# The router's turned tiles made inside the out projections, and the second layer's modulation finished earlier

**Trace summary.** The page is one execution under the profiler, slowest core; times in us unless marked ns, Lnnn a source line. Parts: engine busy times, 40 slices in busy tenths (PEclk is TensorE's granted clock), DMA queues, the critical chain, the costliest instruction groups (busy, mean ns, idle before and its releaser), DMA issues.

```text
span 2382.3 us, 32937 instructions
## 1 busy us (share of the span) xinstructions
PE 2112.3 (89%) x13760; PEld 1076.7 (45%) x13760; DVE 762.8 (32%) x1384; ACT 447.2 (19%) x1008; POOL 121.9 (5%) x119
## 2 busy tenths in 40 slices
PE   5998999818689849999999989999999399999997
PEld 3544666517685413333333334554674144444442
DVE  2143523588874341011011113000681511111113
ACT  2213421575321110000000012000561000000001
POOL 0000000030110000011111000000000000000000
PEclk9999999857679969999999999999999699999999
DMA  7219730132125339999999982210313399999996
GB/s 285 71 64 345 248 130 13 38 95 84 63 77 200 113 126 378 398 395 399 390 398 395 401 343 77 60 44 1 111 41 134 132 408 421 421 421 421 421 421 276
DMA packets 110618, 551.30 MB, mean 231 GB/s; under 512 B 13024, under 2 KB 25824, under 8 KB 61328
## 3 DMA queue, kind: packets, MB, share of 16 engines
q1 hardware_dynamic: 102512, 522.29, 55.6%
q0 software_dynamic: 7168, 23.83, 3.5%
q10 hardware_dynamic: 800, 3.15, 0.3%
HBM read 525.27 MB, written 22.38 MB: 230 GB/s over the span
## 4 chain that ended last, share of the span: by engine, by line
PE 75%; DMA 11%; DVE 9%; ACT 2%; issue 2%; SPq 0%; POOL 0%; DVEq 0%; POOLq 0%; ACTq 0%
PE ps L2104 22%; PE ps L2114 5%; DMA ring_sb<-expert_w_up 5%; PE ps L498 5%; PE ps L1789 3%; PE ps L901 3%; PE ps L2468 3%; PE ps L1821 2%; PE ps L2440 2%; PE ps L2449 2%; PE ps L2132 2%; DMA ring_sb<-ada_w 2%; PE ps L2151 2%; PE ps L900 2%; PE ps L244 2%
## 5 line engine op out<-in xcount | busy, mean ns | idle before, releaser
L2104 PE MATMUL ps<-work_sb 128*32 128x512 f32 (+1 forms) x2432 | 408.1, 593 | 9.6 <-ACT work_sb L2235 5.5
L2104 PE MATMUL ps<-ring_sb,work_sb 128*32 128x512 f32 (+1 forms) x2048 | 300.5, 599 | 16.6 <-DMA ring_sb<-expert_w_up 9.8
L2104 PEld LDWEIGHTS ps<-work_sb 128*32 128x32 f32 (+1 forms) x2432 | 123.0, 120 | 231.5 <-issue 224.2
L2104 PEld LDWEIGHTS ps<-ring_sb,work_sb 128*32 128x32 f32 (+1 forms) x2048 | 87.8, 118 | 204.3 <-issue 198.1
L2291 DVE TENSOR_TENSOR work_sb<-ps,work_sb 128x512 f32<-128x512 f32 x32 | 20.6, 687 | 437.1 <-PE ps L2114 329.8
L2225 ACT ACTIVATE work_sb<-ps 128x1024 f32<-128x1024 f32 x16 | 16.4, 1024 | 515.9 <-PE ps L2114 295.8
L498 PE MATMUL ps<-ring_sb,work_sb 128*128 128x512 f32 (+1 forms) x288 | 109.2, 541 | 0.9 <-DVE work_sb L390 0.9
L2114 PE MATMUL ps<-work_sb 128*32 128x512 f32 x768 | 100.7, 592 | 0.0
L2114 PE MATMUL ps<-ring_sb,work_sb 128*32 128x512 f32 x768 | 100.4, 593 | 0.0
L901 PE MATMUL ps<-work_sb,ring_sb 128*128 128x512 f32 x192 | 98.0, 592 | 0.0
L2310 DVE SCALAR_TENSOR_TENSOR work_sb<-ps,work_sb,gates_sb 128x1024 f32<-128x1024 f32 x16 | 20.5, 1284 | 232.9 <-PE ps L2114 124.8
(11 more groups left out here) (405 smaller groups left out, 2913.2 us busy)
## 6 DMA issues: line engine op xcount, KB each, us to landing
work_sb<-expert_w_down SPq DMA_DIRECT2D x88, 1024.0 KB, 17.4
work_sb<-expert_w_gate SPq DMA_DIRECT2D x64, 1024.0 KB, 9.5
ring_sb<-expert_w_gate SPq DMA_DIRECT2D x64, 1024.0 KB, 10.0
ring_sb<-expert_w_up SPq DMA_DIRECT2D x64, 1024.0 KB, 13.9
work_sb<-expert_w_up SPq DMA_DIRECT2D x56, 1024.0 KB, 14.6
ring_sb<-ada_w SPq DMA_DIRECT2D x96, 512.0 KB, 6.2
ring_sb<-expert_w_down SPq DMA_DIRECT2D x32, 1024.0 KB, 14.4
ring_sb<-wout SPq DMA_DIRECT2D x16, 512.0 KB, 6.5
```

The lines of the kernel that those rows point to most:

```text
L2104: mm = pe.matmul(ps[g:g + wide, bank + n, :], lat_src[:, k, g:g + wide], us[e][:, n * 512:(n + 1) * 512], start=(k == 0), stop=(k == KT - 1))
```

**Timings so far.**

| | before |
|---|---|
| median of 3 runs | 2386.52 us (2384.01 to 2393.23) |
| span of the profiled execution | 2382.3 us |
| PE busy | 2112.3 us (89%) |
| DVE busy | 762.8 us (32%) |
| ACT busy | 447.2 us (19%) |
| mean DMA rate over the span | 231 GB/s |

**Reference program.**

```python
# modulate(h, g, shift, scale) = rms_norm(h, g) * (1 + scale) + shift
...
for layer in range(DEPTH):
    mod_l = jnp.split((s_lat @ ada_w[layer] + ada_b[layer])[:, None, :], 6, axis=-1)
    mod_c = jnp.split((s_ctx @ ada_w[layer] + ada_b[layer])[:, None, :], 6, axis=-1)
    a_lat = modulate(h, ln1_g[layer], mod_l[0], mod_l[1])
    ...
    h = h + mod_l[2] * y_lat          # y_lat = mixer(...) @ w_out
    h = h + mod_l[5] * expert_choice_ffn(modulate(h, ln2_g[layer], mod_l[3], mod_l[4]), *moe)
    ...
def expert_choice_ffn(h, w_router, w_gate, w_up, w_down):
    aff = jax.nn.softmax((h @ w_router).astype(F32), axis=-1)
    gate, idx = lax.top_k(jnp.swapaxes(aff, 1, 2), cap)
    xs = jax.vmap(lambda hb, ib: hb[ib])(h, idx)
    hid = jax.nn.silu(einsum(xs, w_gate)) * einsum(xs, w_up)
    y = einsum(hid, w_down) * gate[..., None]
    return zeros.at[idx].add(y)
```

**Patch.** The second norm's stage is gone as a stage. For each finished tile of `H`, TensorE turns the raw rows (`RT`), multiplies them by router weights that already hold the norm gain and the modulation's scale (`WRM`), and turns the result back; the row's root and the modulation's shift (`CVEC`) are applied to the 16 logits of a token. These steps stand between the products of the out projection, on TensorE in `route_beside_pe` and on VectorE in the loop of `outproj_dve`. The scaled rows `XM` are still made, for the gather. The second layer's modulation is finished in the first out projection, and of its four gates the two of the latents are made in the first pick, out of the odd layer's start. The picked latent indices are signalled ahead of the other index arithmetic, and in layer 0 the first product of a pair waits for half of the turned tokens at a time. The diff, cut to its core:

```diff
-        def gate_bank(l, g):
-            return 6 - 2 * (g % 2) if l else 2 * g
+        def gates_of(l):
+            return [(0, 0), (0, 1), (1, 0), (1, 1)] if l == 0 else [(0, 0), (1, 0)]
+        def gate_at(l, w, v):
+            return GATE[:, w, v, :] if l == 0 else GATE[:, 0, w, :]
...
-                if l == 1 and g == 0:
-                    pe.wait_ge(h_add, BACK0)
-                if l == 1 and g == 1:
-                    pe.wait_ge(modT_ok, MODULATED["n1_1"] - 1)
-                if l == 1 and g > 1:
-                    pe.wait_ge(gate_ok, 4 + g - 1)
...
+                route_beside_pe(pe, 0, j)
+            route_end_pe(pe, 0)
...
+                route_beside_pe(pe, 1, j)
+            route_end_pe(pe, 1)
+        def outproj_dve(dve, l, u0, mm_sem, prod_sem, ok_sem, PROD, banks=(4, 5, 6, 7)):
+            tiles, base = routed_tiles(l), OP0 * l
             n = 2 * len(tiles)
-            for j in range(n + 1):
-                if j < n:
-                    tt, half = tiles[j // 2], j % 2
-                    if j < n - 1:
-                        dve.wait_ge(mm_sem, max(base - 1, 0) + j + 1)
-                    else:
-                        dve.wait_ge(w_free, u0 + KT)
-                    v = 1 if tt < CT else 0
-                    nc.vector.tensor_tensor(PROD[:, j % 4, :], ps[:, banks[j % 4], :], GATE[:, w, v, half * 512:half * 512 + 512],
-                                            ALU.mult).then_inc(ok_sem, 1)
-                if j >= 1:
-                    tt, half = tiles[(j - 1) // 2], (j - 1) % 2
-                    dve.wait_ge(ok_sem, base + j)
-                    if w == 0 and base == 0:
-                        dve.wait_ge(h_back if tt < CT else h_late, 16)
-                    hh = H[:, tt, half * 512:half * 512 + 512]
-                    nc.vector.tensor_tensor(hh, hh, PROD[:, (j - 1) % 4, :], ALU.add).then_inc(prod_sem, 1)
+            for j in range(n):
+                tt, half = tiles[j // 2], j % 2
+                if j < n - 1:
+                    dve.wait_ge(mm_sem, max(base - 1, 0) + j + 1)
+                else:
+                    dve.wait_ge(w_free, u0 + KT)
+                v = 1 if tt < CT else 0
+                nc.vector.tensor_tensor(PROD[:, j % 4, :], ps[:, banks[j % 4], :], gate_at(l, 0, v)[:, half * 512:half * 512 + 512],
+                                        ALU.mult).then_inc(ok_sem, 1)
+                dve.wait_ge(ok_sem, base + j + 1)
+                if l == 0:
+                    dve.wait_ge(h_back if tt < CT else h_late, 16)
+                hh = H[:, tt, half * 512:half * 512 + 512]
+                nc.vector.tensor_tensor(hh, hh, PROD[:, j % 4, :], ALU.add).then_inc(prod_sem, 1)
+                if j == 1 and l == 0:
+                    ada_finish_dve(dve, 1, (0, 1))
+                if j == 2:
+                    router_weights_dve(dve, l)
+                if j % 2 == 0 and j >= 4:
+                    route_sums_dve(dve, l, j // 2 - 2)
+                if j % 2 == 1 and j >= 5:
+                    route_logits_dve(dve, l, (j - 5) // 2)
+                if j % 2 == 1 and j >= 3:
+                    route_dve(dve, l, (j - 3) // 2)
+            last = len(tiles) - 1
+            route_sums_dve(dve, l, last - 1)
+            route_dve(dve, l, last)
+            route_logits_dve(dve, l, last - 1)
+            route_sums_dve(dve, l, last)
+            route_logits_dve(dve, l, last)
...
+        def routed_tiles(l):
+            return YORDER if l == 0 else list(range(CT, NT))
...
+        def route_turn_pe(pe, l, n):
+            tt = routed_tiles(l)[n]
+            pe.wait_ge(op_x, OP0 * l + 2 * n + 2)
+            if n == 0 and l == 0:
+                pe.wait_ge(modT_ok, 5)
+            if n > 0:
+                pe.wait_ge(rt_dve, NT * l + n)
+                pe.wait_ge(rt_act, NT * l + n)
+            for k in range(KT):
+                tr = pe.transpose(ps[:, TURN_BANKS[l][k // 4], k % 4 * P:(k % 4 + 1) * P], H[:, tt, cols(k)], IDENT)
+                if k % 4 == 3:
+                    tr.then_inc(rt_mm, 1)
...
+        def route_logits_pe(pe, l, n):
+            tt = routed_tiles(l)[n]
+            if n > 0:
+                pe.wait_ge(rl_ok, logits_ok(l, 2 * n + 1))
+            for half in range(2):
+                pe.wait_ge((rt_dve, rt_act)[half], NT * l + n + 1)
+                for j in range(4):
+                    k = 4 * half + j
+                    w = WRM[:, 1 if tt < CT else 0, k, :]
+                    w = bass.AP(w.tensor, w.offset, [w.ap[0], [1, 32]])
+                    mm = pe.matmul(ps[32 * j:32 * j + 32, LOGIT_BANK[l], 0:P], w, RT[:, k, :], start=(half == 0), stop=(half == 1))
+            mm.then_inc(rl_mm, 1)
+        def route_back_pe(pe, l, n):
+            pe.wait_ge(rl_ok, logits_ok(l, 2 * n + 3))
+            pe.transpose(ps[:, BACK_BANK[l], 0:P], TURNED, IDENT).then_inc(rl_mm, 1)
...
+        def route_beside_pe(pe, l, j):
+            if j == 1:
+                route_shift_pe(pe, l)
+                if l == 0:
+                    ada_finish_pe(pe, 1, (0, 1))
+            if j >= 4 and j % 2 == 0:
+                route_back_pe(pe, l, j // 2 - 2)
+            if j >= 2 and j % 2 == 0:
+                route_turn_pe(pe, l, j // 2 - 1)
+            if j == 3:
+                route_spread_pe(pe, l)
+            if j >= 3 and j % 2 == 1:
+                route_logits_pe(pe, l, (j - 3) // 2)
+        def route_end_pe(pe, l):
+            last = len(routed_tiles(l)) - 1
+            route_back_pe(pe, l, last - 1)
+            route_turn_pe(pe, l, last)
+            route_logits_pe(pe, l, last)
+            route_back_pe(pe, l, last)
...
+        def route_dve(dve, l, n):
+            tt = routed_tiles(l)[n]
+            dve.wait_ge(rt_mm, 2 * (NT * l + n) + 1)
+            if n > 0:
+                dve.wait_ge(rl_mm, logits_mm(l, 2 * n + 1))
+            nc.vector.tensor_copy(RT[:, 0:4, :].rearrange("p k t -> p (k t)"), ps[:, TURN_BANKS[l][0], :]).then_inc(rt_dve, 1)
+            dve.wait_ge(rt_ok, tile_roots_before(l) + n + 1)
+            nc.vector.reciprocal(stat_t[:, 16 + tt:17 + tt], stat_t[:, 8 + tt:9 + tt]).then_inc(rc_ok, 1)
+            dve.wait_ge(rc_ok, tile_roots_before(l) + n + 1)
+            nc.vector.tensor_scalar(XM[:, tt, :], H[:, tt, :], stat_t[:, 16 + tt:17 + tt], None, ALU.mult).then_inc(xn_ok, 1)
+        def route_sums_dve(dve, l, n):
+            dve.wait_ge(rl_mm, logits_mm(l, 2 * n + 3))
+            if n == 0:
+                nc.vector.tensor_copy(CVEC.rearrange("p v e -> p (v e)"), ps[:, BACK_BANK[l], P:P + 2 * NE]).then_inc(rl_ok, 1)
+            nc.vector.tensor_copy(TURNED, ps[:, LOGIT_BANK[l], 0:P]).then_inc(rl_ok, 1)
+        def route_logits_dve(dve, l, n):
+            tt = routed_tiles(l)[n]
+            dve.wait_ge(rl_mm, logits_mm(l, 2 * n + 4))
+            groups = ps[:, BACK_BANK[l], 0:P].rearrange("p (j e) -> p e j", j=4)[:, 0:NE, :]
+            nc.vector.tensor_reduce(LG[:, tt, :], groups, AX, ALU.add).then_inc(lg_ok, 1)
+            dve.wait_ge(lg_ok, NT * l + n + 1)
+            nc.vector.scalar_tensor_tensor(AFF[:, tt, :], LG[:, tt, :], stat_t[:, 16 + tt:17 + tt],
+                                           CVEC[:, 1 if tt < CT else 0, :], ALU.mult, ALU.add).then_inc(rl_ok, 1)
...
-            runs, _, ctx0 = before(NORMS[2 * l + 1])
-            pe.wait_ge(am_ok, KT * (runs + 1))
-            if l == 0:
-                pe.wait_ge(ac_ok, ctx0 + KT)
-            logits_pe(pe, l, 1)
-            for i, tt in enumerate(tiles_of(l)):
-                if tt == 0:
-                    pe.wait_ge(lg_ctx, 1)
-                elif tt == CT:
-                    pe.wait_ge(lg_lat, l + 1)
-                tr = pe.transpose(ps[:, 6 + tt // 4, tt % 4 * P:tt % 4 * P + P], LT4[:, tt, :], IDENT)
-            tr.then_inc(mo["lg"], 1)
...
+            if l == 0:
+                ada_gates_pe(pe, 1)
...
+                last = nc.vector.tensor_copy(TOKL[r, :], ps[r, 4, e:NE:2])
+            last.then_inc(mo["sg"], 1)
+            if l == 0:
+                for e in range(2):
+                    r = slice(CAP_C * e, CAP_C * e + CAP_C)
+                    last = nc.vector.tensor_copy(TOKC[r, :], ps[r, 4, C0 + e:C0 + NE:2])
+                last.then_inc(mo["sg"], 1)
...
+                    if m == 0 and k % 4 == 0:
+                        pe.wait_ge(mp["xs"], 2 * (NPAIR * l + p) + (k // 4 + 1 if l == 0 else 2))
...
+                        if m == 0 and k == 0:
+                            pe.wait_ge(mp["xsc"], p + 1)
...
-            pe.wait_ge(ada1_in, 32)
-            ada_finish_pe(pe, 1, (0, 1))
-            ada_gates_pe(pe, 1)
...
-            norm_pe(pe, "n2_0", range(NT), XM, True)
...
-            norm_pe(pe, "n2_1", range(CT, NT), XM, False)
```

More of the change, by code:

```diff
@@ L266, in ada_gates_pe @@
                 pe.wait_ge(consts_in, 32)
-            for g in range(4):
-                w, v = g // 2, g % 2
-                if l == 1 and g == 0:
-                    pe.wait_ge(h_add, BACK0)
```

(178 more changed lines are left out.)

92 lines of the change are left out of this document (33 added, 59 removed).

**Effect.** New time over old: 1.0078, so slower.

The changed kernel took 2406.07 us (median of 6 runs, 2393.8 to 2414.51) where the kernel before took 2385.64 us (6 runs, 2382.3 to 2393.23). The ratio on record is 1.0078, with a 95% interval from 1.0049 to 1.0106 (the quotient of these two medians is 1.0086): slower by 0.8%. The profiled executions span 2405.0 and 2382.3 us, 22.7 us apart.

The account below looks back on a forecast made before the run. TensorE was taken to bound both out projections, with a serial router chain behind each. Layer 0 at +8 us, layer 1 about +2.5 and the odd layer's start -3 gave +7 to +8: 2394 us, range 2379 to 2404.

Parts of the forecast that it names:

- the price of what stands between the products of the two out projections: Both out projections: VectorE waits plus added transposes and small products on TensorE, 26 us in layer 0 and 13 in layer 1.
- The waits themselves: Between out-projection products TensorE waits for VectorE's copies, 1.8 and 2.6 us a step: 17 us in layer 0, 8 in layer 1.
- The added transposes and small products: Extra TensorE instructions between the out projections' products: about 9 us in layer 0 and 5 in layer 1.
- The saving behind the last product: Router chain after each out projection's last product shrinks to 8 to 9 us, saving 15 us in layer 0, 10 in layer 1.
- The earlier index signal and the halved wait: Ahead of the experts: earlier index signal and, in layer 0, halved wait for turned tokens save perhaps 3 and 0.5 us.
- The odd layer's start: TensorE loses 7.05 us of gate products there, but the norm's rows on VectorE soon bind; counted as -3 us.
- its slower end: Gaps between products also lower TensorE's granted clock in the out projections, giving about 2405 us; chance of slower 0.30.

**Why the prediction was wrong in size.**

The forecast was 2394 us, a small loss of 7 to 8 us within 0.5%, and a range up to 2404 us; the kernel took 2406.07 us, 20.4 us more than before. The direction was right, and so were the waits that the forecast counted on. The step that failed is the price of what stands between the products of the two out projections: put at 39 us and measured as 53.3, in layer 0 37.6 us for a forecast 26 and in layer 1 15.7 for 13. Nothing was put there for a pause that TensorE made for the router weights (3.5 us), nor for the products themselves running slower (7.0 us in layer 0), and the added instructions were priced a little too low.

The main cause of the slower kernel is the order of VectorE's work in the out projections. After each product TensorE, which runs in program order, needs a copy that VectorE makes only behind that product's own gate and add. With only that order turned round, copies first, the kernel took 2371.51 us instead of 2406.07, and 0.9942 of the time before the change. These waits were foreseen; what the forecast missed came on top of them. The Trainium skill, "Perfetto Trace Analysis", section "Sequencer Loop", has engine instructions wait in their engine's queue until their semaphores are ready. The trace agrees: a small router product waited up to 2.6 us, or the turn back 1.8 us, for VectorE's copy, and the large product behind it started only afterwards.

Point by point:

- The waits themselves, forecast as 17 us in layer 0 and 8 in layer 1 (1.8 and 2.6 us a step): 16.4 and 7.7 measured. Right.
- The added transposes and small products, forecast as 9 and 5 us: 10.7 in layer 0, and 5.9 in layer 1, where with the waits removed its products took 61.1 us against 55.2 before. A little low.
- A wait that was not seen: TensorE paused 3.5 us for the first layer's router weights, 64 KB requested behind 2 MB and 512 KB on one queue. With them requested first the pause was gone.
- The large products themselves, which the forecast left as they were: in layer 0 they took 7.0 us more (89.8 against 82.8 us of TensorE's time). Without the waits, but with the pause for the weights, they took 87.7 us, with the waits but without the pause 88.0, and with neither 87.1. So 2.7 us hang on waits and pause together, where single products took 8.75 and 8.07 us at a granted clock of 0.86 and 0.89. Another 1.8 us lie in the first four half products, ahead of any moved step (15.6 instead of 13.8 us): there the granted clock was 0.50, which is 1.2 GHz, from 732 to 736 us, against 0.89 before the change. TensorE had waited 3.1 us for VectorE just ahead in both kernels, so why the clock came back later stays open. The remaining 2.5 us are not explained either, except that a large product right behind a router product took 7.06 us instead of 6.87 at the full clock. In layer 1 one product took 8.15 us instead of 6.88 to 7.08, at a granted clock of 0.89.
- The saving behind the last product, forecast as 15 and 10 us for the router's chain: 14.4 and 9.8. Right.
- The earlier index signal and the halved wait, forecast as 3 us in layer 0: 6.2 measured, from the last logits to the first expert product (38.1 to 32.0 us). Of these, 2.8 us are the earlier gather, 1.1 its shorter transfer and 2.3 the shorter step from turned tokens to the first product. In layer 1, 0.2 for a forecast 0.5.
- The odd layer's start, forecast as 3 us less although 7.05 us of gate products left TensorE: 2.6 us less, counted from the turned-back rows of layer 0 to the odd layer's first product. The norm's rows on VectorE bound there, as forecast.

Together the savings came to 33.1 us for a forecast 31.5, and the cost to 53.3 for 39. The 3.7 us that this execution's last experts took longer do not seem to belong to the change: with the copies ahead that stage took 484.1 us, against 483.3 before.

The forecast named about 2405 us as its slower end, if the gaps lowered the clock, and the kernel took 2406.07. That the two numbers meet is luck: no working led to the 2405, and of the 12 us beyond 2394 the clock that waits and pause cost accounts for 2.7 us of layer 0's products and about 1 us of layer 1's.

**What to carry to other kernels.**

Work that is tucked between the products of a bound engine should have all its inputs made one step earlier: where the helper engine serves the current product first and the tucked-in work second, its busy share may be low and nearly every microsecond of it still lands on the bound engine (0.34 us more of VectorE's work in a step gave 0.33 us more of TensorE's wait). Look at the order of the helper's instructions, not at its load; moving three calls ahead of the wait turned a loss of 0.8% into a gain of 0.6%. And a small load that a bound engine needs belongs ahead of the large one on the same queue: the 64 KB of router weights landed 2.2 us after their request instead of 8.6, and a pause of 3.5 us was gone.

**What the runs showed of the hardware.**

Short waits between products sometimes cost clock and sometimes not. In the changed kernel's first out projection (stretch, its length, busy us of each engine, granted clock, DMA share, GB/s):

```profile
773.00:785.00 12.00, 10.18 (x39) 4.77 (x40) 2.46 (x6) 0.54 (x2) 0.00 (x0) 0.86 0.22 88
785.00:836.00 51.00, 39.75 (x148) 18.56 (x149) 12.62 (x27) 5.78 (x12) 0.00 (x0) 0.99 0.12 49
836.00:847.00 11.00, 9.29 (x33) 4.17 (x23) 1.67 (x4) 0.00 (x0) 0.00 (x0) 0.89 0.16 61
```

The pattern of waits is the same throughout, but the first and third stretch were granted 0.86 and 0.89, a part of them at 1.2 GHz, and one product in each took 8.75 and 8.07 us; the middle one ran at 2.4 GHz nearly throughout, with products of 6.88 to 7.08 us. The first stretch stands behind the 3.5 us pause for the router weights, and it was slow only with the pause and the waits together. With the weights requested first and the waits as they were, the same product took 7.08 us, while the other stretch was slow again:

```profile
767.40:779.40 12.00, 10.19 (x33) 5.00 (x31) 1.86 (x5) 0.78 (x2) 0.00 (x0) 1.00 0.54 214
828.00:839.00 11.00, 9.29 (x34) 4.17 (x27) 1.76 (x4) 0.00 (x0) 0.00 (x0) 0.89 0.16 64
```

With the waits removed and the pause kept, the clock was 1.00 from 772 to 833 us. With one more VectorE copy in each step, and so waits 0.3 us longer, a single run had four slow products in layer 0 (8.55, 8.77, 7.57 and 8.77 us) and three in layer 1 (8.78, 7.58 and 8.78 us). The Trainium skill, "TensorE: Matmul & The Clock Gate", section "A second HAM failure mode: psum-queue depth-cycling", tells of a bf16 kernel whose short idle times between groups of products came often enough to make the clock swing between its two levels. The trace of this float32 kernel agrees for the stretch from 836 us, behind short waits alone, and not for the 51 us before it.

Layer 0's experts, whose weights keep the DMA engines busy, ran at different rates in different executions. The single run with the weights requested first, over two stretches within the experts:

```profile
1030.00:1160.00 130.00, 124.16 (x1124) 43.66 (x1120) 12.20 (x26) 9.92 (x24) 13.13 (x11) 0.99 1.00 384
1160.00:1290.00 130.00, 125.36 (x1132) 43.89 (x1124) 14.14 (x28) 9.92 (x24) 15.31 (x12) 0.99 1.00 383
```

The changed kernel, the same stretches:

```profile
1030.00:1160.00 130.00, 127.75 (x1172) 44.22 (x1164) 14.15 (x28) 9.92 (x24) 15.32 (x12) 1.00 1.02 397
1160.00:1290.00 130.00, 127.88 (x1172) 44.48 (x1168) 14.15 (x28) 9.92 (x24) 15.31 (x12) 1.00 1.02 399
```

DMA was busy throughout in both, with 384 and 383 GB/s against 397 and 399. The stage took 16.6 us longer in a kernel whose instructions there are the same, and from 895 to 1430 us TensorE waited 16.1 us for the experts' `w_up` weights, against 7.7. For comparison, the changed kernel's own runs lie 20.7 us apart. Why the rate varies is not known, and whether it sets that spread is not shown.
